# The pooled input ahead of the queries' turns in the keys' stage of a transformer layer, with the second half of its weights prepared on ScalarE and VectorE

**Profiler page.** How to read it: one execution, slowest core, us unless ns; L and a number is a source line. 1 busy time by engine, 2 the same in 40 slices (tenths; PEclk the granted TensorE clock), 3 DMA queues, 4 the chain that set the end, 5 groups by cost and what they waited for, 6 DMA issues and landing times.

```text
span 262.0 us, 3604 instructions; the slowest of 8 cores (256.7 to 262.0 us)
## 1 busy us (share of the span) xinstructions
PE 244.7 (93%) x1373; PEld 212.2 (81%) x1373; DVE 179.6 (69%) x247; ACT 163.6 (62%) x209; POOL 68.0 (26%) x65
## 2 busy tenths in 40 slices
PE   7499999999479999899999998999999999999995
PEld 7499999877368987789999886778888888888983
DVE  1568994958876665663344117899896987969872
ACT  2567798755837433656656329796956929849350
POOL 1000070254893564103364265900000000000000
PEclk9769999999759999869999999999999999999999
DMA  6999999262010001999342638999999999998002
GB/s 109 317 320 335 309 346 313 94 240 88 0 40 0 4 0 20 296 291 369 150 160 88 259 139 273 288 298 319 330 338 340 338 331 343 331 324 315 4 0 80
DMA packets 9600, 55.93 MB, mean 213 GB/s; under 512 B 1344, under 2 KB 1600, under 8 KB 4080
## 3 DMA queue, kind: packets, MB, share of 16 engines
q1 hardware_dynamic: 9552, 55.67, 63.9%
q0 software_dynamic: 32, 0.03, 0.1%
HBM read 55.18 MB, written 0.52 MB: 213 GB/s over the span
## 4 chain that ended last, share of the span: by engine, by line
PE 81%; DVE 4%; POOL 3%; DMA 3%; POOLq 3%; ACT 3%; issue 1%; SPq 0%; ACTq 0%
PE ps L1284 20%; PE ps L1286 20%; PE ps L1285 20%; PE ps L1553 6%; PE ps L1533 4%; DMA x_raw<-in_x 3%; POOLq L176 3%; PE ps L1425 2%; PE ps L1460 2%; PE ps L1515 1%; PE ps L1512 1%; ACT w_hi L690 1%; DVE fin L1107 1%; PE ps L1516 1%; DVE kT_lo L1130 1%
## 5 line engine op out<-in xcount | busy, mean ns | idle before, releaser
L973 DVE TENSOR_TENSOR w_lo<-w_raw,w_hi 128x2048 fp32r<-128x2048 f32 x31 | 69.4, 2286 | 6.9 <-ACT w_hi L690 6.9
L690 ACT ACTIVATE w_hi<-w_raw 128x2048 fp32r<-128x2048 f32 (+2 forms) x43 | 72.0, 1721 | 0.0
L648 POOL TENSOR_TENSOR w_lo<-w_raw,w_hi 128x2048 fp32r<-128x2048 f32 (+1 forms) x8 | 33.5, 4195 | 36.1 <-ACT w_hi L690 36.1
L1284 PE MATMUL ps<-w_hi,gT_hi 128*128 128x512 f32 (+1 forms) x96 | 36.6, 381 | 0.3 <-POOL w_lo L648 0.3
L1286 PE MATMUL ps<-w_hi,gT_lo 128*128 128x512 f32 (+1 forms) x96 | 36.0, 375 | 0.0
L1285 PE MATMUL ps<-w_lo,gT_hi 128*128 128x512 f32 (+1 forms) x96 | 36.0, 375 | 0.0
L1284 PEld LDWEIGHTS ps<-w_hi,gT_hi 128*128 128x128 f32 x96 | 18.0, 188 | 4.2 <-POOL w_lo L648 0.7
L1286 PEld LDWEIGHTS ps<-w_hi,gT_lo 128*128 128x128 f32 x96 | 18.0, 188 | 3.5
L1285 PEld LDWEIGHTS ps<-w_lo,gT_hi 128*128 128x128 f32 x96 | 18.1, 188 | 3.3
L1553 PE MATMUL ps<-v,probT 128*128 128x96 f32 x144 | 20.4, 275 | 0.0
L1553 PEld LDWEIGHTS ps<-v,probT 128*128 128x128 f32 x144 | 19.2, 190 | 1.1
(11 more groups left out here) (205 smaller groups left out, 548.8 us busy)
## 6 DMA issues: line engine op xcount, KB each, us to landing
w_raw<-in_w SPq DMA_DIRECT2D x39, 1024.0 KB, 9.4
x_rows<-in_x_rows SPq DMA_DIRECT2D x7, 512.0 KB, 7.6
w_raw<-in_w SPq DMA_DIRECT2D x3, 768.0 KB, 17.1
x_raw<-in_x SPq DMA_DIRECT2D x2, 1024.0 KB, 14.8
w_kv_raw<-in_w_kv SPq DMA_DIRECT2D x2, 576.0 KB, 8.4
x_raw<-in_x SPq DMA_DIRECT2D x1, 1104.0 KB, 22.4
w_kvb_raw<-in_w_kvb SPq DMA_DIRECT2D x1, 1024.0 KB, 25.0
x_raw<-in_x SPq DMA_DIRECT2D x1, 576.0 KB, 8.2
```

The source lines that it names most:

```text
L648: pool.tensor_tensor(w_lo[s][:, 0:w], w_raw[s][:, 0:w], w_hi[hi_slot(n)][:, 0:w].bitcast(F32), ALU.subtract).then_inc(w_lo_on_pool, 1)
L690: last = a.activation(w_hi[hi_slot(n)][:, c], w_raw[s][:, c], ACT.Copy, scale=gain)
L973: last = d.tensor_tensor(w_lo[s][:, 0:w], w_raw[s][:, 0:w], w_h[:, 0:w].bitcast(F32), ALU.subtract)
L1284: pe.matmul(out, l_h, r_h, start=first, stop=False)
```

**Starting point.**

| | before |
|---|---|
| time, three runs | 271.53, 272.55, 285.82 us; median 272.55 |
| span of the profiled execution, slowest core (core 1) | 262.0 us (cores 256.7 to 262.0) |
| PE busy | 244.7 us, 93% |
| DVE busy | 179.6 us, 69% |
| ACT busy | 163.6 us, 62% |
| POOL busy | 68.0 us, 26% |
| chain that ended last | PE 81%, DVE 4%, POOL 3%, DMA 3%, ACT 3% |

**Reference program.**

```python
h = jnp.concatenate([meta, x], axis=1)
z = rms_norm(h, attn_norm_g[l]) @ w_in[l]
u_pool, c_q, c_kv, k_rope = jnp.split(z, [s1, s2, s3], axis=-1)
y_pool = multiscale_pool(u_pool, w_pool[l], pool_scale[l])   # causal window means of 2, 4, 8, 16 tokens, minus u
y_mla = mla_group(c_q, c_kv, k_rope, cos, sin, ...)          # latent attention, 8 heads, rotary part of 32
h = h + jnp.concatenate([y_pool, y_mla], axis=-1) @ w_out[l]
g = rms_norm(h, ffn_norm_g[l])
h = h + (jax.nn.silu(g @ w_gate[l]) * (g @ w_up[l])) @ w_down[l]
return h[:, N_META:]
```

**Modification.** The four groups of the pooled input move from steps 5 to 8 to steps 3 to 6, and the queries' two turns from steps 3 and 4 to steps 7 and 8. The gains of weight tile `T_POOL + 1` are applied by ScalarE (in four blocks, as for `T_POOL`) and by VectorE in the low part, GpSimd's multiplication in place is gone, and GpSimd's low part of that tile too. The high and low parts of `T_POOL` move to step 0 of the loops on ScalarE and VectorE, the low part of `T_POOL + 1` stands at VectorE's step 2. The split of the pooled result (`p_hi`, `p_lo`) moves from step 9 to 7.

```diff
-ON_POOL = (*range(T_POOL + 1, T_FFN), T_FFN + 1, T_FFN + 2)
+ON_POOL = (*range(T_MIX, T_FFN), T_FFN + 1, T_FFN + 2)
@@
-         T_POOL: (4, C_ATTN)}
-GAINED_ON_POOL = T_POOL + 1
+         T_POOL: (4, C_ATTN), T_POOL + 1: (4, C_ATTN + 4)}
@@
+        POOL_AT, TURN_AT = 3, 7
@@ GpSimd
-            s = raw_slot(GAINED_ON_POOL)
-            pool.wait_ge(cols_landed, 16)
-            pool.wait_ge(raw_landed[s], raw_count(GAINED_ON_POOL))
-            w = w_raw[s][:, :].rearrange("p (k c) -> p k c", k=KT // 2)
-            pool.tensor_tensor(w, w, cols[:, C_ATTN + KT // 2:C_ATTN + KT, None].to_broadcast([P, KT // 2, POOLW]),
-                               ALU.mult).then_inc(w_gained, 1)
@@
-                if t == 3:
-                    split_lo(T_POOL + 1)
-                if t >= 5:
-                    windows(t - 5)
+                if POOL_AT <= t < POOL_AT + POOL_GROUPS:
+                    windows(t - POOL_AT)
@@ ScalarE
+                if i == 0:
+                    split_hi(T_POOL)
                 if i == 1:
-                    split_hi(T_POOL)
                     a.wait_ge(fin_ready, 2)
                     a.activation(fac[:, QN0:N_FAC], fin[:, QN0:N_FAC], ACT.Sqrt).then_inc(root_ready, 1)
                 if i == 2:
                     split_hi(T_POOL + 1)
-                if i == 3:
+                if i == TURN_AT:
                     qT_high(0)
-                if i == 4:
+                if i == TURN_AT + 1:
                     qT_high(1)
@@
-                if i == 9:
+                if i == TURN_AT:
                     a.wait_ge(p_ready, POOL_GROUPS)
@@ VectorE
+                if i == 0:
+                    split_lo(T_POOL)
                 if i == 2:
-                    split_lo(T_POOL)
-                if i == 3:
+                    split_lo(T_POOL + 1)
+                if i == TURN_AT:
                     qT_low(0)
-                if i == 4:
+                if i == TURN_AT + 1:
                     qT_low(1)
-                if 5 <= i < 5 + POOL_GROUPS:
-                    pool_input(i - 5)
-                if i == 9:
+                if POOL_AT <= i < POOL_AT + POOL_GROUPS:
+                    pool_input(i - POOL_AT)
+                if i == TURN_AT:
                     d.wait_ge(p_hi_ready, 1)
@@ TensorE
-                    pe.wait_ge(rb_ready, 1)
+                    pe.wait_ge(u_taken, POOL_GROUPS)
@@
-                pe.wait_ge(*((qT_lo_ready, 2) if step == 0 else (u_taken, step)))
+                pe.wait_ge(*((rb_ready, 1) if step == 0 else (u_taken, step)))
@@
-                pe.wait_ge(u_taken, POOL_GROUPS)
+                pe.wait_ge(qT_lo_ready, 2)
@@
-                if i == 3:
+                if POOL_AT <= i < POOL_AT + POOL_GROUPS:
+                    pool_in(i - POOL_AT)
+                if i == TURN_AT:
                     query_turn(0)
-                if i == 4:
+                if i == TURN_AT + 1:
                     query_turn(1)
-                if 5 <= i < 5 + POOL_GROUPS:
-                    pool_in(i - 5)
```

More of the change, by code:

```diff
@@ L350, in build @@
         out_landed = sem("out_landed")
-        w_gained = sem("w_gained")
         w_hi_ready = sem("w_hi_ready")
@@ L652, in _ @@
                 key_rope(t)
-                if t == 3:
-                    split_lo(T_POOL + 1)
-                if t >= 5:
-                    windows(t - 5)
+                if POOL_AT <= t < POOL_AT + POOL_GROUPS:
+                    windows(t - POOL_AT)
                 if t == 6:
                     split_lo(T_MIX)
-            for n in ON_POOL[2:]:
+            for n in ON_POOL[1:]:
                 split_lo(n)
@@ L669, in split_hi @@
                 a.wait_ge(raw_landed[s], raw_count(n))
-                if n == GAINED_ON_POOL:
-                    a.wait_ge(w_gained, 1)
                 before = last_in(hi_slot, n)
```

**Effect.** Slower: a run takes 2.2% more time than it did.

The changed kernel takes 277.91 us (median of 5 runs, 276.20 to 279.98), against 271.62 us (median of 5, lowest 271.28) for the kernel before, run beside it: ratio 1.0223, 95% interval 1.0163 to 1.0284. It is slower by about 2.2%, on the side that was forecast and inside the range, but 3.4 us above the time that was called likeliest. The interval lies on both sides of 2%, so whether the loss is more or less than 2% is not settled. Single disturbed runs, such as one of 285.82 us of the kernel before, are left out of the ratios, means and ranges.

A forecast was written before the change was run, and what follows sets the result against it. TensorE was taken to pace the keys' stage except between 66 and 74 us. Norm delay 4.7 us against 3.4 us won, pooled work done early and 1.5 us at the end gave +1.8, with clock +2: 274.5 us, range 270.0 to 278.5.

The forecast's parts named there:

- Work ahead of key tile 1: Keys' stage, ScalarE and VectorE: load wait 1.0 us, splits 2.55 and 2.92 us put key tile 1's norm 4.7 us later.
- the projection of key tile 4: Keys' stage, TensorE: starts near 77.5 us, not 74.75, with 2 us of pooled work already done.
- What the removed multiplication gives: Keys' stage: without GpSimd's multiplication, VectorE's tiny 128x8 operation shortens, saving about 3.4 us, and the queries' wait goes.
- The place at the stage's end: Keys' stage end: a 0.44 us query turn replaces a 1.9 us pooled group behind splitting; 1.5 us comes back.
- the clock behind the idle stretch: TensorE's clock: an idle stretch of some 2 us might cost clock, raising the sum from +1.8 to +2 us.
- The sum: All terms together: +1.8 us at the scores, taken as +2 us with the clock; likeliest time 274.5 us.
- The rival of a faster kernel: Keys' stage: shorter VectorE chain, earlier useful work restore the clock; 3 us faster, 269.5 us; chance 0.08 of over 2% faster.

The follow-up runs named there:

- gains moved only: Kernel before, in its old order, with the second weight tile's gains on ScalarE and VectorE and its low part moved from GpSimd to VectorE: 270.47 us, ratio 0.990.

**Why the prediction was right in direction and range, and too low.**

The prediction said 274.5 us, within 270.0 and 278.5, from a base of 272.55 us; the kernel took 277.91 us against 271.62 us, ratio 1.0223 (1.0163 to 1.0284). It gave a chance of 0.81 to a time within 2% of before and 0.11 to a slower one; the interval does not decide between these two. The loss was 6.3 us where 2 were forecast.

**The main cause of the outcome.** The change takes a multiplication of weights (and the low part of the same tile) off GpSimd, which is a gain, and puts work in places where it costs more than that. Steps of measured stage length (first key projection to FFN, mean of eight cores, one profile each, on two chips; a kernel profiled twice came out within 0.3 us) give the account: 109.3 us before; 105.2 us with these two moved to ScalarE and VectorE alone (4.1 less); 107.1 us with the pooled groups moved forward as well, but the first weight tile prepared in its old place and the last group kept at the end (1.9 more); 110.9 us with the first weight tile's preparation put at step 0 (3.8 more); 113.5 us with the last pooled group taken from the stage's end too (2.6 more), which is the change. The two last steps, 6.4 us, are the loss: with both undone and the rest of the change kept, the kernel took 275.28 us against 276.87 us for the kernel before (means), ratio 0.994 (0.991 to 0.998), while the change itself had 1.020 (1.017 to 1.024) on that chip. Taken the other way round the parts have about the same size: with only the first tile's preparation put back the stage is 2.8 to 3.1 us shorter than with the change.

**Work ahead of key tile 1: right.** The prediction let ScalarE wait 1.0 us for the load, then split for 2.55 us, and VectorE follow with 2.92 us. Measured on one core: 1.32, 2.56 and 2.74 us. The norm of key tile 1 was to finish 12.3 us after the stage's start, and finished after 12.5 (67.70 less 55.23). Both engines work in order, and the projection of key tile 4 was put 23.9 us after the start; it came after 23.5 us (20.8 before the change). With this preparation back in its old place, TensorE's first wait fell from 5.18 to 0.38 us on that core, and to 0.36 to 0.38 us on all eight.

**What the removed multiplication gives: about right in size, but read from one core.** The prediction took 3.4 us off TensorE's wait for the first key tile, from core 1, where a tiny operation of VectorE took 3.64 us beside GpSimd's multiplication; it takes 0.23 us now. On other cores of the kernel before, the multiplication began later and delayed the queries on GpSimd instead: core 5 of another profile waited 0.35 and 5.41 us, where core 1 had 3.77 and 1.42. The two waits together have a mean of 5.2 and 5.3 us over the cores of the two profiles, and 2.7 us with the multiplication moved alone. As core 1 was among the later ones, the end of the first wait moved more than was forecast: from 15.5 to 17.8 us after the stage's start in the mean, by 2.3 us instead of 1.1 to 1.3. The Trainium skill, SBUF — State Buffer, section "SBUF: two separate sides", says that VectorE, in some of its modes and operand forms, and GpSimd share one port pair that is locked for a whole instruction. The trace agrees: the small operation, listed from 62.58 us, ended with GpSimd's multiplication (62.60 to 66.20 us), at 66.22 us.

**The place at the stage's end: right, and its clock was the mis-sized term.** The prediction said that a pooled group of 1.9 us had hidden behind a key tile's splitting, that a query turn of 0.44 us would not fill that time, and that 1.5 us would come back. The wait there grew from 0.57 to 2.26 us, on every core alike, and the idle time in the rest of the stage by 1.4 to 1.5 us. For the clock the prediction allowed 0.2 us. The stretch at the lower level (0.50 granted, 1.2 GHz) in the rest of the stage grew from 6.8 to 11.9 us in one pair of profiles and from 6.4 to 11.6 us in the other, some 5.2 us more. By an estimate from these figures that is worth 2.6 us at most, if TensorE sets the pace throughout. With the last group back at step 8 the wait was 0.53 us and the stretch 6.0 us again. Measured whole, the end cost 2.6 us of stage (110.9 to 113.5 us), and 3.3 us with the first tile's preparation in its old place (107.1 to 110.4 us), where 1.7 us were forecast. So the term that failed in size is the clock behind the idle stretch. It has no fixed price either: 6.8 us at half cost 1.2 us between two cores of the kernel with the multiplication moved alone, and 1.7 to 2.0 us between cores of the kernel before, as the core at full clock waited longer for ScalarE and VectorE in the scores.

**The sum.** The stated terms do not add to the stated 1.8 us. The projection of key tile 4 later by 2.75 us, less 2 us of pooled work done, plus 1.5 us at the end, make 2.25 us, and 275.0 us as the likeliest time. The prediction does not show where the rest went; it is small beside the miss.

**The rival of a faster kernel** rested on the clock coming back early in the first part. It did not: half clock there was 6.8 and 7.2 us in two profiles before, and 7.3 and 8.8 us in two after. With the multiplication moved alone it was 2.6 us, and that kernel was faster, ratio 0.990 (0.986 to 0.995). So the mechanism exists. The preparation at step 0 undid only a part of it: with that back in its old place the first part had 5.1 and 6.9 us at half clock, in the two kernels that had it so and the pooled groups forward.

**From the stage to the time.** The mean stage grew by 3.7 and 4.2 us, the time by 6.3 us on the chip of the result and 5.6 us on another. On that other chip the spans of the timed runs tell where the rest is: the mean over the cores grew by 4.0 us, the slowest core by 5.3 us, and the part of the time outside the slowest core's span by 0.3 us. The prediction followed one core and had no term for the spread between cores, which the change widened by 1.3 us.

**What stays open.** Why the spread widened is not shown; in two profiles of the changed kernel TensorE's first wait ran from 2.89 to 5.96 us, by core. The 1.9 us of the moved order were not split either; TensorE then waits 1.60 and 1.58 us for the two weight tiles, which it did not do in the old order. Why one core's clock falls at the stage's end and another's does not, after the same wait, is not shown.

**What to carry to other kernels.**

On an engine that works in order, an early preparation delays what stands behind it: put it where the engine has slack, and not ahead of the chain that the pacing engine waits for. At the end of a stage, where the last pieces wait for one another, keep a piece of independent work long enough to fill the wait; here, moving it forward left a hole of 2.26 us and went with 5 us more at half clock in the scores behind it. Read the same wait on every core before pricing it, as it can show up in another place on the next one. And split a change into its parts before judging it: here one part alone gained 4.1 us in the stage and the others lost 8.3.

**What the runs showed of the hardware.**

- The granted clock in the FFN depended on the execution. It was 1.00 throughout in the recorded profile of the kernel before (98.4 us), and 0.81 to 0.88 over stretches of 20 us in another profile of the same kernel (105.1 us on average), as in the changed one. Even from 20 to 40 us, in code that the change does not touch, it was 0.81 to 0.87 in the recorded profile of the changed kernel and 1.00 in that of the kernel before; in a second profile of the changed kernel it was 0.82 on one die and 1.00 on the other. The Trainium skill, TensorE: Matmul & The Clock Gate, section "Seeing it yourself", tells of a peak-current limiter that takes a whole die to 13/16 of its clock once three of its cores run dense products. 13/16 is 0.8125, which agrees with the lowest stretches, 0.81; no run here shows why one execution was spared.
- Idle time some 1.5 us longer at the stage's end went with 5.2 us more at half clock, over 8 cores and in two profiles. And 2.1 us less idle time in the first part went with 4.2 us less of it. The relation is not fixed: after the same wait of 0.55 us, in one profile, the clock fell for 6.8 us on three cores and not at all on five.
- Half clock can cost less than half its length. Two cores with 6.8 us and none of it, alike before, differed by 1.2 us in one profile and by 1.7 to 2.0 us in another, as the one at full clock waited more for ScalarE and VectorE (0.73 and 0.37 us).
- On GpSimd, the last product of the queries' rotation took 2.36 us (gains moved only) beside VectorE's weight split of 2.93 us, 5.02 us (the change with the first weight tile prepared in its old place) beside a split of 5.58 us, and 0.45 us without one (changed kernel): the same kind of collision from the other side.
